# First mixing stage: keys and values of the latent heads written out once, their scores taken in pairs on the halves of the rows

## The chip, the cores and the metric

The kernel runs on one core of a Trainium2 chip. The time is the device time of one execution, in microseconds (us); a run is one such time. Three runs of the kernel before gave a median of 1361.27 us (1361.17 to 1362.48).

## The reference, cut to what matters

Two blocks are computed one after the other, each with two mixing layers and two feed-forward layers, on 256 tokens of width 1024. Only the first mixing layer, `even_mixer`, is touched. It has eight latent heads (a) and eight plain heads (b):

```python
q_a, c_kv, ..., q_b, k_b, v_b, f_in = _split(x @ w_in, EVEN_WIDTHS)
q_lat = einsum('bshd,hrd->bshr', q_a, w_uk) * 64 ** -0.5
...
la = einsum('bthr,btkr->bhtk', q_lat, c_sel) + bias     # selected keys, causal
oa = einsum('bhtk,btkr->bthr', softmax(la), c_sel)
o_a = einsum('bshr,hrd->bshd', oa, w_uv)
...
lb = einsum('bthd,bshd->bhts', q_b, k_b) + forget gates  # causal
ob = einsum('bhts,bshd->bthd', softmax(lb), v_b)
return concatenate([o_a, o_b]) @ w_o
```

`c_kv` has rank 128 and is shared by the eight latent heads; a head has 64 columns. The selection and the causal rule reach the scores as a mask, the position bias as a table of one skewed row block per head.

## The kernel before, in words

Every engine has a program written out in order: `even_pe` (TensorE, PE), `even_act` (ScalarE, ACT), `even_dve` (VectorE, DVE), `even_pool` and `even_sp`. Nothing is scheduled by a planner; what a loop step `i` issues, and the semaphore waits ahead of it, are in the text of these functions. Weights come in tiles of 128x2048 through three raw buffers; ACT makes a high part of each and GpSimd or DVE the rest, some tiles ahead (`act_weights`, L345, and its like). `output` (L499) multiplies the mixed rows `MS` by the last four tiles of the stage, `ev_o`; its first product is the first L460 behind the stage.

After the projections the attention is one software pipeline over `i` from -2 to 21 (L1157 to L1186 on PE, L1316 to L1343 on ACT, L1414 to L1435 on DVE). Heads 0 to 7 are the plain ones, 8 to 15 the latent ones. For head h, in this order:

- step h: PE makes the scores in bank `eS[h % 2]` (`top_pe`, L989). From the third head on it first waits for `a_ex`, the exponentials of head h-2, that held that bank. DVE takes the maxima (`top_dve`, L1011), ACT the exponentials (`soft_act`, L1027).
- step h+2: DVE takes the reciprocal of the sums and scales the rows (`normal_dve`, L1038 and L1041).
- step h+3: PE turns the three 128x128 blocks (`turn_pe`, L1000); the copy out of the bank is ACT's for even heads (L1065) and DVE's for odd ones (L1072).
- step h+4 and on: PE multiplies by the values. Plain heads go in pairs: two heads of 64 columns, side by side in one bank (`values_b`, L1204). ACT then writes the high part of the pair to `MS` (`ms_high`, L528) and DVE the rest (`ms_low`, L532).

A latent head costs more steps. `latent_query` (L1215) carries its query to rank 128 in a product with `WK`; ACT copies that to one of three buffers (L1341). `score_a` (L1226) then makes for each half of the tokens three products: the query with `CT`, the identity with the bias rows `Bh` (which adds the bias), and the bf16 identity with the mask `MB`. The result of `value_a` (L1239) has rank 128, one head at a time in bank 6; DVE copies it out (L1429); `posts_a` (L1248) multiplies two such heads by `WV`. Two transposes of `CT` (L1183) and a copy (L1435) make the token-major `CN` that `value_a` needs.

The waits that make this order matter: ACT, DVE and PE each work strictly down their text, so a wait holds all that stands behind it.

Of the kernel before, what the change touches and what calls it, by code (L numbers as in the profile page):

```python
# [173 lines left out]
def program(nc, T, out):  # L174
    with ExitStack() as ctx:
# [908 lines left out]
        QA, CN = QI, KI  # L1084
# [6 lines left out]
        QL = [R(256) for _ in range(2)] + [RR[1][:, 0:256]]  # L1091
# [7 lines left out]
        e_cn, e_ct, e_qp, e_ql, e_oa, e_po = (mark("e_" + k) for k in ("cn", "ct", "qp", "ql", "oa", "po"))  # L1099
# [14 lines left out]
        def even_pe():  # L1114

            project_first(bank[4])
            pe.wait_ge(r_pt.sem, 8)
            bias_rows_pe(range(6))
            project(ea + 1, bank[5])
            bias_rows_pe((6, 7))  # L1120
            mem_pe()
            pe.wait_ge(b_out.sem, 6)
            project(ea + 2, bank[6])
            pe.wait_ge(e_ac.sem, 1)
            pe.wait_ge(x_lo.sem, 4)
# [24 lines left out]
            acc = [[bank[0]], [bank[1]]]  # L1150
            accumulate([ev_], XS, [0, 1, 2, 3], 512, acc, no_wait, True, False)
            accumulate([ev_ + 1], XS, [4, 5, 6, 7], 512, acc, no_wait, False, True)
            pe.wait_ge(e_ac.sem, 6)
            project(eb, bank[4])
            pe.wait_ge(e_cum.sem, 8)
            pe.wait_ge(cb_in.sem, 1)
            for i in range(-2, 22):  # L1157
                if 0 <= i < 16:
                    if i == 0:
                        pe.wait_ge(e_ac.sem, 13)  # L1160
                    if i == 1:
                        pe.wait_ge(e_ac.sem, 14)
                    top_pe(i, 0, eS, lambda o, h=i: score_b(o, h) if h < 8 else score_a(o, h - 8))
                if 0 <= i - 3 < 16:
                    turn_pe(i - 3, 0, eT, eP, epairs)
                if 0 <= i - 4 < 8 and i % 2:
                    turned_pe(i - 5, 0)
                    turned_pe(i - 4, 0)
                    values_b(i - 5)
                if 8 <= i - 4 < 16:  # L1170
                    turned_pe(i - 4, 0)
                    value_a(i - 12)
                if 0 <= i - 13 < 8 and i % 2 == 0:
                    posts_a(i - 14)
                if i == 0:
                    pe.wait_ge(e_ac.sem, 12)
                    project(eb + 1, bank[7])
                if i == 3:
                    pe.wait_ge(e_ac.sem, 17)
                    project(ec, bank[7])  # L1180
                    pe.wait_ge(e_ac.sem, AT_CT)
                    for tt in range(2):
                        ins = pe.transpose(bank[6][:, 128 * tt:128 * tt + 128], CT[:, 128 * tt:128 * tt + 128], ident)  # L1183
                    ins.then_inc(e_ct.up())
                if 0 <= i - 6 < 8:
                    latent_query(i - 6)  # L1186
            output(eo, 8, ms_ready(E0, lambda k: (k + 4) % 8))
# [16 lines left out]
        def values_b(h):  # L1204

            pair_free(h // 2)
            pe.wait_ge(e_ac.sem, AT_VB)
            o = ePAIR[h // 2 % 2]
            for r in range(2):
                pe.matmul(o[64 * r:64 * r + 64, 0:256], VB[:, 64 * (h + r):64 * (h + r) + 64], ePT[r][:, 0:256], start=True, stop=False)  # L1210
            for r in range(2):
                pe.matmul(o[64 * r:64 * r + 64, 128:256], VB[:, 512 + 64 * (h + r):576 + 64 * (h + r)], ePT[r][:, 256:384],
                          start=False, stop=True).then_inc(a_va.up())

        def latent_query(h):  # L1215
            q = slice(64 * (h % 2), 64 * (h % 2) + 64)
            c = 256 * (h // 2)
            pe.wait_ge(e_ac.sem, AT_QA[h // 2] if h else 18)
            if h == 0:
                pe.wait_ge(d_wk, 16)  # L1220
            else:
                pe.wait_ge(e_ql.sem, h)
            pe.matmul(bank[7][:, 0:256], WK[q, 128 * (h // 2):128 * (h // 2) + 128], QA[q, c:c + 256], start=True,
                      stop=True).then_inc(e_qp.up())

        def score_a(o, h):  # L1226
            if h == 0:
                pe.wait_ge(d_bh, 16)
                pe.wait_ge(e_mb.sem, 3)
            pe.wait_ge(e_ql.sem, h + 1)  # L1230
            ql = QL[h % 3]
            for tt in range(2):
                a, b = esegs[tt]
                pe.matmul(o[:, a:b], ql[:, 128 * tt:128 * tt + 128], CT[:, 0:b - a], start=True, stop=False)
                pe.matmul(o[:, a:b], ident, Bh[:, 256 * h + 128 - 128 * tt:256 * h + 256], start=False, stop=False)
                last = pe.matmul(o[:, a:b], identb, MB[:, a:b], start=False, stop=True)
            return last

        def value_a(h):  # L1239
            if h == 0:  # L1240
                pe.wait_ge(e_cn.sem, 1)
            else:
                pe.wait_ge(e_oa.sem, h)
            pt = ePT[h % 2]
            pe.matmul(bank[6][:, 0:256], CN[:, 0:128], pt[:, 0:256], start=True, stop=False)
            pe.matmul(bank[6][:, 128:256], CN[:, 128:256], pt[:, 256:384], start=False, stop=True).then_inc(a_va.up())

        def posts_a(h):  # L1248

            p = 4 + h // 2  # L1250
            pair_free(p)
            if h == 0:
                pe.wait_ge(d_wv, 16)
            for r in range(2):
                pe.wait_ge(e_oa.sem, h + r + 1)
                pe.matmul(ePAIR[p % 2][64 * r:64 * r + 64, 0:256], WV[:, 64 * (h + r):64 * (h + r) + 64], OA[r], start=True,
                          stop=True).then_inc(e_po.up())

        def even_act():
# [55 lines left out]
            out_of(eb, 1, QA[:, 0:256])  # L1315
            for i in range(-2, 22):  # L1316
                if 0 <= i - 3 < 16:
                    copy_act(i - 3, 0, eT, ePT, 384)
                if 0 <= i - 4 < 8 and i % 2:
                    p = (i - 4) // 2  # L1320
                    ac.wait_ge(a_va.sem, i - 3)
                    ms_high(4 + p, ePAIR[p % 2][:, 0:256])
                if 0 <= i - 13 < 8 and i % 2 == 0:
                    p = (i - 13) // 2
                    ac.wait_ge(e_po.sem, i - 12)
                    ms_high(p, ePAIR[p % 2][:, 0:256])
                if i == 0:
                    act_weights(eb + 3)
                if i == 1:
                    ac.wait_ge(w_done, DONE[eb + 1])  # L1330
                    ac.activation(QA[:, 256:768], bank[7][:, :], ACT.Copy).then_inc(e_ac.up())
                if i == 3:
                    act_weights(ec + 2)
                if i == 4:
                    out_of(ec, 0, QA[:, 768:1024])
                if 0 <= i - 6 < 8:
                    h = i - 6
                    ac.wait_ge(e_qp.sem, h + 1)
                    if h >= 3:
                        ac.wait_ge(a_sc.sem, 8 + h - 2)  # L1340
                    ac.activation(QL[h % 3], bank[7][:, 0:256], ACT.Copy, scale=0.125).then_inc(e_ql.up())  # L1341
# [6 lines left out]
        def even_dve():  # L1348
# [65 lines left out]
            for i in range(-2, 22):  # L1414
# [6 lines left out]
                if 0 <= i - 4 < 8 and i % 2:  # L1421
                    p = (i - 4) // 2
                    ms_low(4 + p, ePAIR[p % 2][:, 0:256])
                if 0 <= i - 12 < 8:
                    h = i - 12
                    ve.wait_ge(a_va.sem, 8 + h + 1)
                    if h >= 2:
                        ve.wait_ge(e_po.sem, h - 1)
                    ve.tensor_copy(OA[h % 2], bank[6][:, 0:256]).then_inc(e_oa.up())  # L1429
                if 0 <= i - 13 < 8 and i % 2 == 0:  # L1430
                    p = (i - 13) // 2
                    ms_low(p, ePAIR[p % 2][:, 0:256])
                if i == 4:
                    ve.wait_ge(e_ct.sem, 1)
                    ve.tensor_copy(CN, bank[6][:, 0:256]).then_inc(e_cn.up())  # L1435
# [1396 lines left out]
```

## Time and profile before

| | us |
|---|---|
| median of 3 runs (lowest, highest) | 1361.27 (1361.17, 1362.48) |
| profiled execution, span from first to last instruction | 1361.3 |
| PE busy | 1337.7 (98%) |
| DVE busy | 1023.2 (75%) |
| ACT busy | 783.7 (58%) |
| pipeline of the attention on PE, first score to first output product | 81.6 to 138.35 |

The span is the profiled execution's own time; it agrees with the median of the runs. In the rows of the timeline a PE line is given by its start and its length; the ends of matmuls are modelled and overlap the next start, so that costs below are taken from start to start. "x2" after an f32 matmul of the program is its two passes.

### The profile page before, as it was taken

How to read it: one execution, taken by the hardware profiler on the slowest of the kernel's cores; microseconds unless marked ns; L12 is line 12 of the kernel's file. 1: busy time of each engine (PE TensorE's matmuls, PEld its weight loads, DVE VectorE, ACT ScalarE, POOL GpSimd, SP SyncE). 2: the span in 40 equal slices, each digit the busy share in tenths (PEclk: the TensorE clock that was granted, in tenths of full speed). 3: DMA queues.
4: the chain of work that ended last, by engine and by line, in shares of the span. 5: the costliest groups of instructions: out<-in, count | busy, mean ns of one | idle time of the engine just before them, and what ended most of it. 6: DMA issues, size and time to landing. Idle time of an engine off the chain costs nothing. (4 is left out here: it accounts for less than half of the span.)

```text
span 1361.3 us, 20748 instructions
## 1 busy us (share of the span) xinstructions
PE 1337.7 (98%) x8197; PEld 1160.3 (85%) x8197; DVE 1023.2 (75%) x1681; ACT 783.7 (58%) x1268; POOL 147.7 (11%) x131
## 2 busy tenths in 40 slices
PE   7999999999999999999999999999999999999998
PEld 7887888888898788887987888888789998888887
DVE  5866578777896788778788677666567997786765
ACT  5644266666443566554677566555557875655553
POOL 4770300000100000000000000000302224000000
PEclk9999999999999999999999999999999999999999
DMA  8623165655563455553543255555344345455551
GB/s 315 230 80 125 62 222 213 238 196 198 191 237 138 169 202 218 194 196 136 205 156 112 96 214 216 216 188 189 150 159 182 129 152 186 150 190 204 192 196 73
DMA packets 38175, 242.17 MB, mean 178 GB/s; under 512 B 4416, under 2 KB 6848, under 8 KB 10688
## 3 DMA queue, kind: packets, MB, share of 16 engines
q1 hardware_dynamic: 38080, 240.86, 48.5%
q8 instruction: 65, 1.06, 0.3%
q14 instruction: 30, 0.25, 0.1%
HBM read 236.89 MB, written 2.64 MB: 176 GB/s over the span
## 5 line engine op out<-in xcount | busy, mean ns | idle before, releaser
L319 DVE TENSOR_TENSOR wlo<-raw,whi 128x2048 fp32r<-128x2048 f32 (+1 forms) x179 | 401.2, 2246 | 102.4 <-ACT whi L296 100.4
L296 ACT ACTIVATE whi<-raw 128x2048 fp32r<-128x2048 f32 x195 | 370.5, 1904 | 83.7 <-PE ps L471 39.8
L408 PE MATMUL ps<-XS,whi 128*128 128x512 f32 x1392 | 331.7, 390 | 0.0
L408 PEld LDWEIGHTS ps<-XS,whi 128*128 128x128 f32 x1392 | 257.8, 188 | 52.1 <-issue 0.6
L460 PE MATMUL ps<-whi,MS 128*128 128x512 f32 x960 | 233.5, 391 | 0.0
L460 PEld LDWEIGHTS ps<-whi,MS 128*128 128x128 f32 x960 | 177.5, 188 | 35.9 <-issue 0.4
L413 PEld LDWEIGHTS ps<-XS,wlo 128*128 128x128 f32 x1392 | 178.5, 191 | 6.8
L413 PE MATMUL ps<-XS,wlo 128*128 128x256 f32 x1392 | 180.6, 283 | 0.0
L388 PE MATMUL ps<-XS,whi 128*128 128x256 f32 x672 | 168.0, 290 | 0.0
L389 PE MATMUL ps<-XS,whi 128*128 128x256 f32 x672 | 164.4, 284 | 0.0
L304 POOL TENSOR_TENSOR wlo<-raw,whi 128x512 fp32r<-128x512 f32 x90 | 124.2, 1410 | 195.0 <-ACT whi L296 107.0
L1540 ACT ACTIVATE ar<-ps 128x256 f32<-128x256 f32 x176 | 57.3, 377 | 146.1 <-PE ps L413 145.9
L388 PEld LDWEIGHTS ps<-XS,whi 128*128 128x128 f32 x672 | 129.6, 193 | 1.1 <-issue 0.3
L389 PEld LDWEIGHTS ps<-XS,whi 128*128 128x128 f32 x672 | 129.7, 193 | 0.4
L547 POOL TENSOR_TENSOR st<-st 128x1 f32<-128x1 f32 x24 | 16.7, 696 | 984.9 <-DVE st L724 521.5
L471 PE MATMUL ps<-wlo,MS 128*128 128x512 f32 x480 | 122.5, 389 | 0.0
L471 PEld LDWEIGHTS ps<-wlo,MS 128*128 128x128 f32 x480 | 90.1, 188 | 18.8
L1566 DVE TENSOR_TENSOR ar<-ps,ar 128x256 f32<-128x256 f32 x176 | 66.1, 418 | 43.4 <-ACT ar L1540 43.4
L395 PE MATMUL ps<-XS,wlo 128*128 128x256 f32 x672 | 88.4, 283 | 0.0
L395 PEld LDWEIGHTS ps<-XS,wlo 128*128 128x128 f32 x672 | 84.1, 192 | 0.0
L1546 ACT ACTIVATE ar<-ar,pc 128x256 f32<-128x256 f32 x88 | 40.1, 502 | 46.9 <-DVE ar L1566 46.9
L528 ACT ACTIVATE MS<-ar 128x256 fp32r<-128x256 f32 x104 | 42.2, 405 | 22.6 <-DVE ar L1595 9.6
(330 smaller groups left out, 1546.3 us busy)
## 6 DMA issues: line engine op xcount, KB each, us to landing
raw<-in_up SPq DMA_DIRECT2D x88, 1024.0 KB, 4.8
raw<-in_down SPq DMA_DIRECT2D x44, 1024.0 KB, 4.9
raw<-in_hg_t SPq DMA_DIRECT2D x16, 1024.0 KB, 4.8
raw<-in_od_t SPq DMA_DIRECT2D x8, 1024.0 KB, 5.6
raw<-in_ev_a SPq DMA_DIRECT2D x6, 1024.0 KB, 9.2
raw<-in_wa_o SPq DMA_DIRECT2D x6, 1024.0 KB, 4.9
raw<-in_hg_o SPq DMA_DIRECT2D x6, 1024.0 KB, 4.9
raw<-in_ev_o SPq DMA_DIRECT2D x4, 1024.0 KB, 5.9
```

The lines of the kernel that those rows point to most:

```text
L296: ac.activation(parts_of(m)[0][:, 0:w], raw[m % NRAW][:, 0:w], ACT.Copy).then_inc(w_hi)
L304: ins = po.tensor_tensor(lo[:, c], r[:, c], hi[:, c].bitcast(F32), ALU.subtract)
L319: ve.tensor_tensor(lo[:, c], r[:, c], hi[:, c].bitcast(F32), ALU.subtract).then_inc(w_lo_v)
L388: pe.matmul(d, hi[:, c], XS[:, k, 0:256], start=(k == 0 and i == some[0]), stop=False)
L389: pe.matmul(d, hi[:, c], XS[:, k, 256:512], start=False, stop=False)
L395: last = pe.matmul(d, lo[:, c], XS[:, k, 0:256], start=False, stop=(k == 7 and i == some[-1]))
L408: pe.matmul(banks[i][:, 0:512], hi[:, c], XS[:, k, 0:512], start=(k == 0), stop=False)
L413: last = pe.matmul(banks[i][:, 0:256], lo[:, c], XS[:, k, 0:256], start=False, stop=(k == 7))
L460: pe.matmul(accs[tt][h][:, 0:c], x, hi[:, n * j + c * h:n * j + c * h + c], start=(begin and x is sh), stop=False)
L471: ins = pe.matmul(accs[tt][h][:, 0:c], sh, lo[:, n * j + c * h:n * j + c * h + c], start=False, stop=end)
L1540: ac.activation(o[:, 256 * i:256 * i + 256], b[:, 256:512], ACT.Copy).then_inc(f_cb.up())
L1566: ins = ve.tensor_tensor(o[:, c], up_banks(k, j)[i][:, 0:256], o[:, c], ALU.add)
```

## The change

The keys and values of all latent heads are now computed once from `CT`. PE turns `WK` (four transposes ahead of the first score; ACT copies the result back over `WK`). In steps 2 and 4 `latent_keys` makes the keys of four heads each (two products of 128x256), in steps 5 and 6 `latent_values` the values of 128 tokens each (one product of 128x512). ACT copies each to `KA` or `VA`, which lie in `yb`, in steps 3, 5, 6 and 7. `latent_query`, its eight copies, the turned `CT`, `value_a`, its eight copies and `posts_a` are gone.

The scores of two latent heads are made together, every second step, by `scores_a`: the queries and keys have 64 rows each, so the two heads lie on the two halves of the rows. The four products with the identity that add the bias, and the two with the mask (now one of 128x384 per head), follow for one head and then the other. Since both banks are written in one go, it waits for the exponentials of both heads before (`a_ex` 8+h). Values are taken in pairs for all heads (`values_pair`), and the scale 0.125 moves to the copies of the queries. The loop ends two steps earlier.

```diff
@@ even_pe
+            pe.wait_ge(e_ac.sem, 10)
+            pe.wait_ge(d_wk, 16)
+            for p in range(4):
+                last = pe.transpose(bank[6][:, 128 * p:128 * p + 128], WK[:, 128 * p:128 * p + 128], ident)
+            last.then_inc(e_kv.up())
...
-            for i in range(-2, 22):
-                if 0 <= i < 16:
+            for i in range(-2, 20):
+                if 0 <= i < 8:
...
+                if 8 <= i < 16 and i % 2 == 0:
+                    scores_a(i - 8)
+                if i in (2, 4):
+                    latent_keys(i // 2 - 1)
+                if i in (5, 6):
+                    latent_values(i - 5)
                 if 0 <= i - 3 < 16:
                     turn_pe(i - 3, 0, eT, eP, epairs)
-                if 0 <= i - 4 < 8 and i % 2:
+                if 0 <= i - 4 < 16 and i % 2:
                     turned_pe(i - 5, 0)
                     turned_pe(i - 4, 0)
-                    values_b(i - 5)
-                if 8 <= i - 4 < 16:
-                    turned_pe(i - 4, 0)
-                    value_a(i - 12)
-                if 0 <= i - 13 < 8 and i % 2 == 0:
-                    posts_a(i - 14)
+                    values_pair(i - 5)
...
+        def latent_keys(j):
+            pe.wait_ge(e_ka.sem, 1 + j)
+            for p in range(2):
+                c = 256 * j + 128 * p
+                last = pe.matmul(bank[6][:, 256 * p:256 * p + 256], WK[:, c:c + 128], CT, start=True, stop=True)
+            last.then_inc(e_kv.up())
+
+        def latent_values(j):
+            if j == 0:
+                pe.wait_ge(e_ac.sem, 18)
+                pe.wait_ge(d_wv, 16)
+            else:
+                pe.wait_ge(e_ka.sem, 3)
+            pe.matmul(bank[7 - j][:, 0:512], CT[:, 128 * j:128 * j + 128], WV, start=True, stop=True).then_inc(e_kv.up())
+
+        def scores_a(h):
+            c = 256 * (h // 2)
+            pe.wait_ge(e_ac.sem, AT_QA[h // 2])
+            pe.wait_ge(e_ka.sem, 2 + h // 4)
...
+            pe.wait_ge(a_ex.sem, 8 + h)
             for tt in range(2):
                 a, b = esegs[tt]
+                for r in range(2):
+                    q = slice(64 * r, 64 * r + 64)
+                    pe.matmul(eS[r][:, a:b], QA[q, c + 128 * tt:c + 128 * tt + 128], KA[q, c:c + b - a], start=(tt == 0), stop=False)
             for r in range(2):
+                for tt in range(2):
+                    a, b = esegs[tt]
+                    pe.matmul(eS[r][:, a:b], ident, Bh[:, 256 * (h + r) + 128 - 128 * tt:256 * (h + r) + 256], start=False, stop=False)
+                pe.matmul(eS[r][:, 0:384], identb, MB, start=False, stop=True).then_inc(a_sc.up())
@@ even_act
+            ac.wait_ge(e_kv.sem, 1)
+            ac.activation(WK, bank[6][:, :], ACT.Copy).then_inc(e_ka.up())
...
+                if i in (3, 5, 6, 7):
+                    j = (3, 5, 6, 7).index(i)
+                    ac.wait_ge(e_kv.sem, j + 2)
+                    dst = KA[:, 512 * j:512 * j + 512] if j < 2 else VA[:, 512 * j - 1024:512 * j - 512]
+                    ac.activation(dst, bank[[6, 6, 7, 6][j]][:, :], ACT.Copy).then_inc(e_ka.up())
                 if 0 <= i < 16:
                     soft_act(i, 0, eS, eP, eNM, esegs)
```

On PE, in the rounds of the latent heads (L1223 is the product of `latent_query`, L1234 to L1236 are the scores of one head with bias and mask, L1000 the turns, L1210 and L1212 values). Before, two of the heads that are scored while the last plain heads are turned:

```order
L1223 MATMUL ps<-ar 128x256
L1234 MATMUL ps<-ar 128x128
L1235 MATMUL ps<-ar,cc 128x128
L1236 MATMUL ps<-ar,cb 128x128
L1234 MATMUL ps<-ar 128x256
L1235 MATMUL ps<-ar,cc 128x256
L1236 MATMUL ps<-ar,cb 128x256
L1000 MATMUL ps<-cc,ar 128x128 x3
L1223 MATMUL ps<-ar 128x256
```

Now, one whole round of two heads (L1249 are the scores on the halves, L1253 the bias, L1254 the mask, L1213 and L1215 values):

```order
L1249 MATMUL ps<-yb,ar 128x128 x2
L1249 MATMUL ps<-yb,ar 128x256 x2
L1253 MATMUL ps<-ar,cc 128x128
L1253 MATMUL ps<-ar,cc 128x256
L1254 MATMUL ps<-ar,cb 128x384
L1253 MATMUL ps<-ar,cc 128x128
L1253 MATMUL ps<-ar,cc 128x256
L1254 MATMUL ps<-ar,cb 128x384
L1000 MATMUL ps<-cc,ar 128x128 x6
L1213 MATMUL ps<-ar 64x256 x2
L1215 MATMUL ps<-ar 64x128 x2
```

Two heads' scores stand in one piece now, and the turns of two heads and one pair of values behind them, where before each head's scores were followed by a turn.

On DVE, from the last maxima of the stage on (L1011 maxima, L1038 and L1041 the scaling of a head, L1072 the copy of a turned odd head, L532 the low part of a pair), now:

```order
L1011 TENSOR_REDUCE ar<-ps 128x1 x2
L1038 RECIPROCAL ar<-ar 128x2
L1041 TENSOR_SCALAR ar<-ar 128x128
L1041 TENSOR_SCALAR ar<-ar 128x256
L532 TENSOR_TENSOR MS<-ps,MS 128x256
L1038 RECIPROCAL ar<-ar 128x2
L1041 TENSOR_SCALAR ar<-ar 128x128
L1041 TENSOR_SCALAR ar<-ar 128x256
L1072 COPY ar<-ps 128x384
```

The low part of a pair (L532) stands ahead of the scaling of the next head, and the copies of single latent heads (L1429 before) are gone from between them.

## Rows read from the trace of the kernel before

**Rows 1.** The page, part 1: busy time of each engine.
```profile
PE 1337.7 (98%) x8197; PEld 1160.3 (85%) x8197; DVE 1023.2 (75%) x1681; ACT 783.7 (58%) x1268; POOL 147.7 (11%) x131
```

**Rows 2.** Timeline of PE, first rounds: start, length, engine, line, operation, [idle before].
```profile
104.08 0.70 PE L1223 MATMUL ps<-ar 64*128 64x256 f32 x2
104.71 0.49 PE L1234 MATMUL ps<-ar 128*128 128x128 f32 x2
105.03 0.39 PE L1235 MATMUL ps<-ar,cc 128*128 128x128 f32 x2
...
105.31 0.65 PE L1234 MATMUL ps<-ar 128*128 128x256 f32 x2
105.80 0.59 PE L1235 MATMUL ps<-ar,cc 128*128 128x256 f32 x2
...
106.34 0.49 PE L1000 MATMUL ps<-cc,ar 128*128 128x128 f32 x3
...
109.02 0.49 PE L1000 MATMUL ps<-cc,ar 128*128 128x128 f32 x3
109.44 0.65 PE L1210 MATMUL ps<-ar 128*64 128x256 f32 x4
...
110.24 0.70 PE L1223 MATMUL ps<-ar 64*128 64x256 f32 x2
```

**Rows 3.** Timeline of PE, later rounds and the end of the stage.
```profile
118.99 0.60 PE L1245 MATMUL ps<-ar 128*128 128x256 f32 x2
...
119.73 0.70 PE L1223 MATMUL ps<-ar 64*128 64x256 f32 x2
...
128.62 0.49 PE L1000 MATMUL ps<-cc,ar 128*128 128x128 f32 x3
...
138.35 3.93 PE L460 MATMUL ps<-whi,MS 128*128 128x512 f32 x16
```

**Rows 4.** Timeline of PE: two waits in the steps of the plain heads.
```profile
90.88 0.49 PE L1194 MATMUL ps<-gb,ar 128*128 128x128 f32 x2 [0.79 <-ACT ar L1027]
...
98.64 0.55 PE L1000 MATMUL ps<-cc,ar 128*128 128x128 f32 x3 [1.27 <-DVE ar L1041]
```

**Rows 5.** Timeline of DVE, beside the scores of rows 2.
```profile
105.04 0.42 DVE L532 TENSOR_TENSOR MS<-ps,MS 128x256 fp32r<-128x256 f32 x1 [0.71 <-ACT MS L528]
106.54 0.62 DVE L1011 TENSOR_REDUCE ar<-ps 128x1 f32<-128x128 f32 x2 [1.08 <-PE ps L1236]
...
107.74 0.55 DVE L1072 COPY ar<-ps 128x384 f32<-128x384 f32 x1
```

**Rows 6.** Timeline of ACT: a copy of 128x512, and one round.
```profile
88.43 0.60 ACT L1331 ACTIVATE ar<-ps 128x512 f32<-128x512 f32 x1 [2.84 <-PE ps L395]
...
110.40 0.49 ACT L1065 ACTIVATE ar<-ps 128x384 f32<-128x384 f32 x1 [1.72 <-PE ps L1212]
110.79 0.38 ACT L528 ACTIVATE MS<-ps 128x256 fp32r<-128x256 f32 x1
111.05 0.39 ACT L1341 ACTIVATE ar<-ps 128x256 f32<-128x256 f32 x1
111.32 0.38 ACT L1027 ACTIVATE ar<-ps,ar 128x128 f32<-128x128 f32 x1
...
112.02 0.23 ACT L1027 ACTIVATION_READ_ACCUMULATOR ar<-ps,ar 128x1 f32 x1
```

**Rows 7.** Timeline of PE, the selection stage: two heads on the halves of the rows.
```profile
39.48 0.93 PE L1141 MATMUL ps<-ar 64*128 64x128 f32 x8 [1.61 <-ACT ar L1291]
40.34 0.39 PE L388 MATMUL ps<-XS,whi 128*128 128x256 f32 x1
```

**Rows 8.** Stretches: length, busy PE, PEld, DVE, ACT, POOL, granted clock, DMA share, GB/s.
```profile
37.90:39.40 1.50, 0.00 (x0) 0.00 (x0) 1.50 (x6) 0.98 (x2) 0.04 (x1) 1.00 0.92 385
41.00:44.50 3.50, 3.50 (x19) 3.50 (x18) 2.68 (x9) 3.31 (x4) 0.55 (x1) 0.51 1.09 387
97.20:100.20 3.00, 1.73 (x15) 1.13 (x14) 2.96 (x8) 0.73 (x5) 2.51 (x3) 1.00 0.00 0
```

More of the change, by code:

```diff
@@ L1083, in program @@
         WK, WV = R(512), R(512)
-        QA, CN = QI, KI
+        QA = QI
+        KA, VA = yb[:, 0, :], yb[:, 1, :]
         S = R(384)
@@ L1090, in program @@
         eNM = [R(8) for _ in range(4)]
-        QL = [R(256) for _ in range(2)] + [RR[1][:, 0:256]]
         ePT = [R(384) for _ in range(2)]
@@ L1098, in program @@
         e_fz, e_ab, e_ln, e_cum, e_mb = mark("e_fz"), mark("e_ab"), mark("e_ln"), mark("e_cum"), mark("e_mb")
-        e_cn, e_ct, e_qp, e_ql, e_oa, e_po = (mark("e_" + k) for k in ("cn", "ct", "qp", "ql", "oa", "po"))
+        e_kv, e_ka = mark("e_kv"), mark("e_ka")
         esegs = [(0, 128), (128, 384)]
@@ L1180, in even_pe @@
                     project(ec, bank[7])
[L1181 to L1186, printed above, removed]
             output(eo, 8, ms_ready(E0, lambda k: (k + 4) % 8))
@@ L1202, in pair_free, with values_pair @@
                 pe.wait_ge(ms_lo.sem, E0 + p - 1)
-        def values_b(h):
+        def values_pair(h):
             pair_free(h // 2)
-            pe.wait_ge(e_ac.sem, AT_VB)
-            o = ePAIR[h // 2 % 2]
+            if h < 8:
+                pe.wait_ge(e_ac.sem, AT_VB)
+            else:
+                pe.wait_ge(e_ka.sem, 5)
+            o, V, c = ePAIR[h // 2 % 2], VB if h < 8 else VA, 64 * (h % 8)
             for r in range(2):
-                pe.matmul(o[64 * r:64 * r + 64, 0:256], VB[:, 64 * (h + r):64 * (h + r) + 64], ePT[r][:, 0:256], start=True, stop=False)
+                pe.matmul(o[64 * r:64 * r + 64, 0:256], V[:, c + 64 * r:c + 64 * r + 64], ePT[r][:, 0:256], start=True, stop=False)
@@ L1211, in values_b @@
             for r in range(2):
-                pe.matmul(o[64 * r:64 * r + 64, 128:256], VB[:, 512 + 64 * (h + r):576 + 64 * (h + r)], ePT[r][:, 256:384],
+                pe.matmul(o[64 * r:64 * r + 64, 128:256], V[:, 512 + c + 64 * r:576 + c + 64 * r], ePT[r][:, 256:384],
                           start=False, stop=True).then_inc(a_va.up())
-        def latent_query(h):
-            q = slice(64 * (h % 2), 64 * (h % 2) + 64)
+        def latent_keys(j):
[4 more added lines that the diff above has]
+            last.then_inc(e_kv.up())
@@ L1219, in latent_query @@
             if h == 0:
[L1220 to L1226, printed above, removed]
+                pe.wait_ge(e_mb.sem, 3)
             if h == 0:
                 pe.wait_ge(d_bh, 16)
-                pe.wait_ge(e_mb.sem, 3)
-            pe.wait_ge(e_ql.sem, h + 1)
-            ql = QL[h % 3]
+            pe.wait_ge(a_ex.sem, 8 + h)
@@ L1232, in score_a @@
             for tt in range(2):
                 a, b = esegs[tt]
[L1234 to L1246, printed above, removed]
@@ L1314, in even_act @@
             heads_of(eb, 0, KX, 3)
-            out_of(eb, 1, QA[:, 0:256])
-            for i in range(-2, 22):
+            out_of(eb, 1, QA[:, 0:256], 0.125)
+            ac.wait_ge(e_kv.sem, 1)
+            ac.activation(WK, bank[6][:, :], ACT.Copy).then_inc(e_ka.up())
+            for i in range(-2, 20):
                 if 0 <= i - 3 < 16:
                     copy_act(i - 3, 0, eT, ePT, 384)
-                if 0 <= i - 4 < 8 and i % 2:
+                if 0 <= i - 4 < 16 and i % 2:
                     p = (i - 4) // 2
                     ac.wait_ge(a_va.sem, i - 3)
[L1322 to L1326, printed above, removed]
+                    ms_high((p + 4) % 8, ePAIR[p % 2][:, 0:256])
                 if i == 0:
@@ L1330, in even_act @@
                     ac.wait_ge(w_done, DONE[eb + 1])
-                    ac.activation(QA[:, 256:768], bank[7][:, :], ACT.Copy).then_inc(e_ac.up())
+                    ac.activation(QA[:, 256:768], bank[7][:, :], ACT.Copy, scale=0.125).then_inc(e_ac.up())
                 if i == 3:
@@ L1334, in even_act @@
                 if i == 4:
[L1335 to L1341, printed above, removed]
+                    out_of(ec, 0, QA[:, 768:1024], 0.125)
+                if i in (3, 5, 6, 7):
[3 more added lines that the diff above has]
+                    ac.activation(dst, bank[[6, 6, 7, 6][j]][:, :], ACT.Copy).then_inc(e_ka.up())
                 if 0 <= i < 16:
@@ L1413, in even_dve @@
                 ve.scalar_tensor_tensor(MB[:, a:a + 128], S[:, a:a + 128], NEG, cmb, ALU.add, ALU.add).then_inc(e_mb.up())
-            for i in range(-2, 22):
+            for i in range(-2, 20):
                 if 0 <= i < 16:
@@ L1420, in even_dve @@
                     copy_dve(i - 3, 0, eT, ePT, 384)
-                if 0 <= i - 4 < 8 and i % 2:
+                if 0 <= i - 4 < 16 and i % 2:
                     p = (i - 4) // 2
[L1423 to L1435, printed above, removed]
+                    ms_low((p + 4) % 8, ePAIR[p % 2][:, 0:256])
             dve_weights(NEXT[0])
```

12 lines of the change are left out of this document (2 added, 10 removed).

## The prediction

> **What bounds the kernel now.** I read the page first: PE is busy for 98% of the span [rows 1], so a microsecond counts where PE works without a break or waits in a chain. The change touches only the pipeline of the attention, so I then read the timelines of PE, DVE and ACT between 81 and 139 us. There are three kinds of stretch. In the steps of the plain heads PE stands still twice, for ACT's exponentials (0.79) and for DVE's scaling (1.27) [rows 4]. In the first rounds of the latent heads PE issues without a break: two heads take 110.24 - 104.08 = 6.16 us [rows 2]. From the last head's scores on, which end at 128.62, to the first output product at 138.35 there are 9.73 us [rows 3] in which the remaining heads pass through turn, copy, values, copy and posts one behind the other.
>
> All that follows is counted from that first output product. Its first tile needs only the pairs of heads already finished, and the splitting of the next weight tiles stands behind the last copy of the stage on ACT, before and after. No DMA is added, removed or moved past another, and the two small weight loads are issued far ahead. So what the first output product gains or loses, the kernel gains or loses. The sum is made against the profiled execution, whose span of 1361.3 is the median within 0.03; I subtract from 1361.27. A measurement of this kernel can tell about 0.2%, 2.7 us, from no change.
>
> **Part one: what is moved ahead of the first latent scores.** In rows 2 that score begins at 104.71; I look for its new time.
>
> - Four transposes of `WK` stand before the first score. Three take 109.44 - 109.02 = 0.42 with the switch to values behind them, so four cost about 0.5, and every later PE step starts so much later.
> - The first keys, two products of 128x256, cost 0.43 each by the bias product of that shape (105.80 to the mask's end at 106.34, less the mask's 0.11 at equal share per column). They stand just ahead of PE's wait of 0.79 for the exponentials [rows 4]: about hidden.
> - The second keys (0.86) and the first values (a product of 128x512, 2 x 0.43 = 0.86) stand ahead of the wait of 1.27 [rows 4]; two transposes of `CT` (0.28) go. At that turn, at 98.64 before, PE is 0.5 + 0.86 + 0.86 - 0.28 - 1.27 = 0.67 late, say 0.6, since a part of the transposes' 0.5 is the switch.
> - From there ACT leads. Turn 0.42; values to the start of ACT's copy 110.40 - 109.44 = 0.96; copy 0.39, high part 0.26 [rows 2, 6]; then, new, the copy of the second keys, 0.60 by the row at 88.43 [rows 6]. That ends at 98.64 + 0.6 + 2.6 = 101.9, and the second values product, which writes the same bank, waits for it. Then 0.86, two turns of 0.42, one plain head's scores of 0.9 (a latent head's 1.63 from 104.71 to 106.34 without the bias products) and the next values: ACT copies at 105.5, writes the high part, copies the last values (0.60 again) and only then makes the exponentials of head 7, 0.93 from 111.32 to 112.25 [rows 6]. These end at 107.7.
>
> Here is the wait that the change adds: `scores_a` writes both banks, so it needs head 7's exponentials, not head 6's. Behind it on PE stand the turns of heads 5 and 6, which need nothing from it. The two `latent_query` products between (0.63 each, 104.08 to 104.71) are gone, but PE only waits in their place. First latent scores at 107.7 instead of 104.71: **3.0 late**.
>
> **Part two: a round of two heads.** PE's own work for the scores: the four products on the halves; bias 0.23 + 0.43 and mask 0.16 per head, 0.82 (105.03 to 105.31 and 105.80 to 106.34 [rows 2]). The four products have a near row, the selection stage's pair on the halves, 40.34 - 39.48 = 0.86 [rows 7], and it is the same shape; I take 0.86. It lies between 0.81, one head's two products as if the second were free (105.03 - 104.71 and 105.80 - 105.31), and 1.62, both heads one after the other. Together 2.50, against 2 x (0.63 + 1.63) = 4.52 before. With two turns and a pair of values (0.80, 109.44 to 110.24) PE has some 4.1 us of work in a round where it had 6.16.
>
> But the round is no longer PE's. The Trainium skill (TensorEngine Tiling (Array Packing), Key Properties) lets tiles of the array work in parallel and says that a change of tiling mode drains the engine. By that alone a pair would cost one head's 0.81, and 4 x 0.05 = 0.2 us less in all; the row of 0.86 has both effects in it and decides.
>
> The chain of a round, since one text orders each engine: the first head's scores land with DVE after 0.86 + 0.82 and the hand-over, 106.54 - 106.34 = 0.20: 1.88. DVE takes its maxima and scales the head two before: 107.74 - 106.54 = 1.20. Only then comes the copy of the odd head that PE turned meanwhile, 0.55 [rows 5]. The values of that pair wait for it: 0.96 to ACT's copy, copy 0.39, high part 0.26 and, behind these on ACT, the second head's exponentials, 0.93 [rows 6]. Sum 6.17, with two hand-overs not in these rows 6.3. Then the next pair may be scored. Three rounds lie between the first pair's scores and the last pair's: 18.9, so that the last pair begins at 126.6. **PE idles some 2 us of each round**, and a round is no faster than two heads were.
>
> **Part three: the tail.** From the last pair on: 1.88 + 1.20 + 0.55 to the copy's end, values begin at 3.7. 0.96, copy 0.39, high part 0.38; DVE's low part, 0.42, stands ahead of the next scaling, which is 1.20 - 0.62 = 0.58; copy 0.55, values 0.96, copy 0.39, high part 0.38, low part 0.42, the last odd head's copy 0.55, values 0.80. That is 10.5, 10.6 with hand-overs: 126.6 + 10.6 = 137.2. What left this stretch is `value_a`, 119.73 - 118.99 = 0.74 a head [rows 3], the eight copies of DVE (about the 0.42 of a 128x256 row of rows 5) and the posts, at most a pair of values each. ACT loses eight copies of 0.39 and gains five of 0.60, about even.
>
> **Sum:** 137.2 against 138.35 is 1.1 us sooner, 1360.2. Unknown sizes: the pair of score products from -0.05 to +0.76, four times; the late start and the hand-overs 0.5 each way, the tail 0.4. From 1358.6 to about 1364.
>
> **The clock.** In the selection stage PE stood still for 1.5 us, with the clock at 1.00, worked for one pair and some projection, and from 41.0 to 44.5 the granted clock was 0.51, the 1.2 GHz level, with PE busy throughout [rows 7, 8]. After the stretch from 97.2 to 100.2, with 1.73 of 3.00 us busy, it did not fall [rows 8]. The new rounds lie between: a wait of 2.5 us before the first pair, then about 2 of 6.3 in each. Where PE works without a break one fall costs half of 3.5, 1.7; in a round PE holds 3.9 of the chain's 6.3, so about 1.0. One fall is as likely as none, so the forecast is 1360.2 to 1361.2; I name 1360.6.
>
> **Rivals.**
>
> - *The clock falls in every round.* The first wait, three rounds and the tail: 4 x 1.0 + 1.7 = 5.7 on 1360.2 gives 1365.9, slower. It passes +2.7 from 3.8 us of falls on, four of the five. For it: the waits are longer than the 1.61 of rows 7. Against it: the stretch at 97.2, much like a round, kept its clock. The Trainium skill (TensorE: Matmul & The Clock Gate, HAM oscillation) tells of a kernel whose short bursts between waits each started cold; by that rule this rival is the case, and rows 8 show one stretch for it and one against. Chance 0.20.
> - *PE's work decides after all.* If the chain of copies were slack, the stage would shrink by PE's saving: per pair 2.0 of scores and 2 x 0.74 + 0.48 - 0.80 = 1.2 of values and posts, 12.8 in all, less 0.5 + 4 x 0.86 - 0.28 = 3.7 added: 9.1, 1352. Against it: the chain follows from the texts, and rows 4 show PE waiting in just that way. Chance 0.07.
> - *The halves do not run side by side*, so the change does not do what it says: 1.62 a pair, 4 x 0.76 = 3.0 on 1360.2, 1363.2. Against it: rows 7 have eight passes in 0.86. Chance 0.05.
>
> **How the numbers follow.** The forecast has 0.63, 0.05 is left for what I did not see. Faster by over 0.2% (below 1358.5): the second rival and 0.03 of the forecast, 0.10. Slower by over 0.2% (above 1364.0): most of the first rival's several falls, 0.13, and 0.04 of the rest, 0.17. The same: 0.73. The range leaves out the second rival and the worst half of the first: 1358.3 to 1364.4.
>
> **What would show it.** Right: the first pair's scores begin near 107.7 behind an exponential, rounds of 6.1 to 6.4 us with PE idle about 2, the first output product near 137. Wrong: rounds near 4 us (the chain is slack), a pair's products near 1.6, or the granted clock at 0.5 in several rounds.

## The result and the profile after

| | before | changed |
|---|---|---|
| median of 8 runs each (lowest, highest), us | 1362.10 (1360.87, 1363.12) | 1366.22 (1364.24, 1368.29) |
| ratio | | 1.0031 [1.0021, 1.0041] |
| profiled execution: span, us | 1361.3 | 1363.2 |
| from the first product of the attention pipeline to the first output product, us | 56.74 | 58.82 |

The change makes the kernel slower by 4.1 us [2.9, 5.6], outside the range of the prediction and more than the 0.2% that the prediction counted as no change. Below, "the stage" is the stretch of the last row, and its tail is the part from the last pair of heads on. A run's time is about 1.3 us above the span of its own profile (1364.49 against 1363.2 here).

The page of the changed kernel, part 1, beside [rows 1]:

```profile
PE 1331.9 (98%) x8171; PEld 1155.4 (85%) x8171; DVE 1017.9 (75%) x1672; ACT 782.8 (57%) x1265; POOL 148.0 (11%) x131
```

PE is busy for 5.8 us less than before, and the time is longer: PE's work was not what this stage waited for. The timeline of PE shows where the saving went (L1249 are the scores on the halves, L1253 the bias, L1000 the turns, L460 the first output product; the first line is the turning of `WK`, with which the pipeline now begins):

```profile
80.54 0.60 PE L1158 MATMUL ps<-cc,ar 128*128 128x128 f32 x4
...
106.57 0.93 PE L1249 MATMUL ps<-yb,ar 64*128 64x128 f32 x8 [2.29 <-ACT ar L1027]
107.42 0.92 PE L1253 MATMUL ps<-ar,cc 128*128 128x128 f32 x4
...
108.34 0.82 PE L1253 MATMUL ps<-ar,cc 128*128 128x128 f32 x4
...
109.88 0.55 PE L1000 MATMUL ps<-cc,ar 128*128 128x128 f32 x3 [0.23 <-DVE ar L1041]
...
113.04 0.93 PE L1249 MATMUL ps<-yb,ar 64*128 64x128 f32 x8 [1.77 <-ACT ar L1027]
...
125.98 1.65 PE L1249 MATMUL ps<-yb,ar 64*128 64x128 f32 x8 [1.77 <-ACT ar L1027]
...
139.36 0.97 PE L460 MATMUL ps<-whi,MS 128*128 128x512 f32 x3
```

Where [rows 2] have PE issuing without a break, each pair of heads now begins behind a wait for ACT's exponentials: 2.29 us before the first pair, 1.77 or 1.78 before each of the others. A round takes 113.04 - 106.57 = 6.47 us; two heads took 6.16. The last pair's products take 1.65 where the others take 0.93. The granted clock of the stretches goes with it (columns as in [rows 8]; the first is one round, the second lies in the tail):

```profile
106.50:113.00 6.50, 4.47 (x32) 3.12 (x32) 3.29 (x12) 2.48 (x10) 0.00 (x0) 1.00 1.00 416
...
125.50:132.20 6.70, 6.22 (x24) 4.58 (x24) 1.64 (x6) 1.25 (x6) 0.00 (x0) 0.51 0.00 0
```

In the round PE is busy for 4.47 of 6.50 us at a clock of 1.00, the 2.4 GHz level. Behind the last wait, from 125.5 to 132.2, the granted clock is 0.51, the 1.2 GHz level; such a stretch is called a fall below. The stage before had no such stretch: from 60 to 138 its granted clock was 1.00, and the one in [rows 8] lies ahead of that, at 41.0.

DVE and ACT show the chain that PE waits for. DVE, beside [rows 5]: the maxima of the first head, the scaling of the head two before, and behind these the copy of the odd head.

```profile
108.55 0.62 DVE L1011 TENSOR_REDUCE ar<-ps 128x1 f32<-128x128 f32 x2 [2.96 <-PE ps L1254]
...
109.27 0.55 DVE L1041 TENSOR_SCALAR ar<-ar 128x128 f32<-128x128 f32 x2
109.74 0.55 DVE L1072 COPY ar<-ps 128x384 f32<-128x384 f32 x1
```

ACT, beside [rows 6]: a copy of the unfolded values ahead of head 7's exponentials, and the second head's exponentials of a round behind the copy and the high part:

```profile
105.02 0.61 ACT L1335 ACTIVATE yb<-ps 128x512 f32<-128x512 f32 x1
105.50 0.38 ACT L1027 ACTIVATE ar<-ps,ar 128x128 f32<-128x128 f32 x1
...
111.33 0.49 ACT L1065 ACTIVATE ar<-ps 128x384 f32<-128x384 f32 x1 [1.21 <-PE ps L1215]
111.71 0.38 ACT L528 ACTIVATE MS<-ps 128x256 fp32r<-128x256 f32 x1
111.97 0.37 ACT L1027 ACTIVATE ar<-ps,ar 128x128 f32<-128x128 f32 x1
```

DVE stood idle for 2.96 us before the maxima and ACT for 1.21 before its copy: within a round all three engines wait for one another in turn.

### The profile page after: what moved, and what is told of

Its sections match the earlier page's. It is cut to its first block and busy times, and to the rows that moved or that the text cites. A ratio compares the mean times of both kernels' runs of the same rounds, so it can differ in the third digit from the quotient of the medians.

```text
span 1363.2 us, 20659 instructions
## 1 busy us (share of the span) xinstructions
PE 1331.9 (98%) x8171; PEld 1155.4 (85%) x8171; DVE 1017.9 (75%) x1672; ACT 782.8 (57%) x1265; POOL 148.0 (11%) x131
## 5 line engine op out<-in xcount | busy, mean ns | idle before, releaser
L460 PE MATMUL ps<-whi,MS 128*128 128x512 f32 x960 | 233.5, 391 | 0.0
L460 PEld LDWEIGHTS ps<-whi,MS 128*128 128x128 f32 x960 | 177.6, 188 | 35.5 <-DVE MS L532 0.3
```

The lines of the kernel that those rows point to most:

```text
L460: pe.matmul(accs[tt][h][:, 0:c], x, hi[:, n * j + c * h:n * j + c * h + c], start=(begin and x is sh), stop=False)
```

## The experiments

Two theories stood against each other. **Clock:** without falls of the clock the change would be about even, as the sum said, and the measured 4.1 us are falls that the new waits let in. **Chain:** the sum itself is wrong, and the chain of waits is longer than it said. All edits start from the changed kernel, and every ratio is to the kernel before.

### Idle products in PE's waits

PE fills its waits with products that nobody reads (bf16 identity with `MB` into a bank that is free then): 12 before the first pair, 9 in each round, 12 in the tail.

```diff
+                filler({7: 12, 9: 9, 11: 9, 13: 9, 16: 6, 18: 6}.get(i, 0))
...
+        def filler(n):
+            if n:
+                pe.wait_ge(e_ka.sem, 4)
+                pe.wait_ge(e_mb.sem, 3)
+            for _ in range(n):
+                pe.matmul(bank[7][:, 0:384], identb, MB, start=True, stop=True)
```

> The changed kernel with idle work added: behind the values in the steps where PE then waits, bf16 products of the identity with the mask into a bank that nobody reads (12 ahead of the first latent pair, 9 in each of the three rounds, 6 twice in the tail; 128x384, 0.16 us each), so that PE works through most of its waits. If the fall of the granted clock is what made the change slower than forecast: clock 1.00 from the first latent pair to the first output product, that product 2 to 3 us sooner after the loop's start than the 58.8 us of the changed kernel's profile, and the median near 1362. If the chain of waits alone is the cause: rounds of 6.5 us as before, no gain, the median near 1366 or a little later.

Measured: 1361.73 us (11 runs), ratio to before 0.9996 [0.9987, 1.0005]. More work on PE made the kernel 4.5 us faster by the medians, and 4.8 by the two ratios (1.0031 and 0.9996), whose intervals do not meet. PE's timeline:

```profile
105.72 0.93 PE L1257 MATMUL ps<-yb,ar 64*128 64x128 f32 x8 [0.23 <-ACT ar L1027]
...
112.19 0.93 PE L1257 MATMUL ps<-yb,ar 64*128 64x128 f32 x8 [0.20 <-ACT ar L1027]
...
125.13 0.93 PE L1257 MATMUL ps<-yb,ar 64*128 64x128 f32 x8 [0.20 <-ACT ar L1027]
...
135.86 3.92 PE L460 MATMUL ps<-whi,MS 128*128 128x512 f32 x16
```

The stage as one stretch, from the first turn of `WK` to the first output product:

```profile
79.70:135.86 56.16, 53.15 (x374) 38.49 (x372) 29.24 (x99) 27.47 (x91) 11.08 (x9) 1.00 0.22 92
```

The round is 6.47 as without the idle products, so they cost the chain nothing, and the granted clock of the stage is 1.00. The tail is 135.86 - 125.13 = 10.73, where the changed kernel had 139.36 - 125.98 = 13.38. So this execution shows the change without falls: 56.16 against 56.74 before, 0.6 sooner.

### The changed kernel, three more executions

No edit; each execution was profiled.

> The changed kernel as it is, one more profiled execution. The first profile of it shows one fall of the granted clock in the stage (from 125.5 to 132.2), and the time is 4.5 us above that of the kernel with idle products. Theory (several falls per execution): of this and the two other looks most show two or more stretches with the granted clock near 0.5 between the first pair and the first output product, at differing places, and the way from the first transposes of WK to the first output product is 56.2 (the kernel with idle products) plus 1.2 to 1.6 for each 3.4 us of such a stretch. Rival (the time is lost after the stage): the stage stays at 56 to 59 and what follows the first output product takes over 1225 us.

> As the first of the three looks: theory, two or more stretches with the granted clock near 0.5 inside the stage, at other places than in the other looks, and the stage longer than 56.2 by 1.2 to 1.6 for each; rival, a stage of 56 to 59 and over 1225 us after it.

> As the first of the three looks: theory, two or more stretches with the granted clock near 0.5 inside the stage, at other places than in the other looks, and the stage longer than 56.2 by 1.2 to 1.6 for each; rival, a stage of 56 to 59 and over 1225 us after it.

Times of 1367.34, 1368.68 and 1369.84: two of the three are longer than any of the eight runs of the result, so these need not be typical of it. Stretches of the first: the stage, and the two places at the lower level:

```profile
80.50:139.82 59.32, 47.51 (x322) 35.93 (x320) 29.35 (x99) 27.51 (x91) 11.13 (x9) 0.94 0.22 88
106.50:110.00 3.50, 3.47 (x16) 2.49 (x17) 0.25 (x2) 0.00 (x0) 0.00 (x0) 0.57 1.00 407
127.50:130.80 3.30, 3.27 (x13) 2.28 (x14) 0.00 (x0) 0.00 (x0) 0.00 (x0) 0.50 0.00 0
```

The same of the second:

```profile
81.89:141.13 59.24, 47.58 (x322) 35.92 (x320) 29.24 (x99) 27.47 (x91) 11.00 (x9) 0.94 0.22 88
108.00:111.40 3.40, 3.40 (x15) 2.38 (x16) 0.12 (x1) 0.00 (x0) 0.00 (x0) 0.53 1.00 417
128.60:131.90 3.30, 2.98 (x12) 2.04 (x13) 0.00 (x0) 0.17 (x2) 0.00 (x0) 0.51 0.00 0
```

And of the third:

```profile
83.26:142.54 59.28, 47.58 (x322) 36.14 (x321) 29.32 (x99) 27.51 (x91) 11.03 (x9) 0.94 0.22 88
110.50:114.00 3.50, 3.50 (x15) 2.68 (x14) 1.25 (x6) 0.92 (x4) 0.00 (x0) 0.52 1.01 426
117.20:120.60 3.40, 3.30 (x14) 2.31 (x15) 0.00 (x0) 0.00 (x0) 0.00 (x0) 0.53 0.02 7
```

Each has exactly two falls in the stage, the first two at the first and the last pair, the third in the first and the second round, with PE busy throughout each of them. The stage is 59.24 to 59.32, 3.1 above the 56.16 without falls. What one costs stands in PE's timeline of the first (the second line is the bias of the second head):

```profile
106.53 1.28 PE L1249 MATMUL ps<-yb,ar 64*128 64x128 f32 x8 [2.29 <-ACT ar L1027]
...
109.50 1.25 PE L1253 MATMUL ps<-ar,cc 128*128 128x128 f32 x4
...
114.59 0.93 PE L1249 MATMUL ps<-yb,ar 64*128 64x128 f32 x8 [1.77 <-ACT ar L1027]
...
121.06 0.93 PE L1249 MATMUL ps<-yb,ar 64*128 64x128 f32 x8 [1.77 <-ACT ar L1027]
```

114.59 - 106.53 = 8.06 with a fall, 121.06 - 114.59 = 6.47 without: **1.6 us a fall**; the other five falls of these three executions cost 1.5 to 1.6, by the same reckoning against 6.47 or 10.73. The first profile's single one of double length cost 13.38 - 10.73 = 2.65. The theory holds for the stage. But the rival has a part too: behind the first output product these three took 1226.2, 1226.3 and 1226.0 us, against 1223.8 in the first profile and 1222.95 before. In the first of the three that part has a fall of its own (the granted clock is 0.57 from 1175.0 to 1179.0); in the other two, and in the two profiles compared with, it has none but in the last 3 us of the span. There PE stands idle for 11.7 and 12.4 us in these two, against 9.8 before and 9.9 in the first profile.

### Which waits let the clock fall

Idle products in the rounds alone, and in the first wait and the tail alone (each shown against the kernel with all of them):

```diff
-                filler({7: 12, 9: 9, 11: 9, 13: 9, 16: 6, 18: 6}.get(i, 0))
+                filler({9: 9, 11: 9, 13: 9}.get(i, 0))
```

> The changed kernel with idle work in the three rounds alone (9 products of 128x384 each), none ahead of the first latent pair and none in the tail. If every long wait can let the clock fall: part of the gain of the full idle work, between 1362 and 1366, about 1364, with falls left at the first pair or in the tail. If the rounds' waits are what lets it fall: the whole gain, 1362. If only the wait of 2.3 us ahead of the first pair does: no gain, 1366.

```diff
-                filler({7: 12, 9: 9, 11: 9, 13: 9, 16: 6, 18: 6}.get(i, 0))
+                filler({7: 12, 16: 6, 18: 6}.get(i, 0))
```

> Idle products only before the first pair (12) and in the tail (12), none in the three rounds. Theory (each wait can let the clock fall, and each fall costs 1.2 to 1.6): the rounds' share of the 4.5 us stays. With idle products in the rounds alone the kernel took 1363.2, so they saved 3.0 there and 1.5 more came from the two ends; here I expect 1366.2 - 1.5 = 1364.7, between 1363.5 and 1365.5, with granted clock near 0.5 in one or more rounds. Rival (one fall, wherever it lands, and the next waits are then harmless): the fall only moves, and the time stays at 1365.5 to 1367.

In the rounds alone: 1363.23 us (11 runs), 1.0010 [1.0001, 1.0019]. Its profile has one fall, at the first pair, behind the longest wait that was left, 2.29 us (a stretch):

```profile
107.50:111.00 3.50, 3.50 (x15) 2.48 (x16) 0.03 (x1) 0.00 (x0) 0.00 (x0) 0.51 0.95 396
```

At the ends alone: 1364.44 us (8 runs), 1.0021 [1.0011, 1.0032]. That is the theory's number, and the savings of the two, 3.0 and 1.8 against 1366.22, add up to the 4.5 as nearly as the runs can tell. But the profile, of an execution of 1365.83, shows no share by place: still two falls, at the second and the last pair, whose waits had no idle products, and a stage as long as in the three executions above (stretches):

```profile
81.66:140.96 59.30, 51.44 (x347) 38.23 (x345) 29.36 (x99) 27.52 (x91) 11.14 (x9) 0.94 0.21 88
114.50:117.90 3.40, 3.40 (x17) 2.50 (x14) 0.79 (x4) 0.17 (x1) 0.00 (x0) 0.56 0.28 113
128.60:131.90 3.30, 3.21 (x13) 2.22 (x14) 0.00 (x0) 0.00 (x0) 0.00 (x0) 0.50 0.00 0
```

So the time looks like a sum over places, and the falls do not: in the three executions they changed places by themselves. In both profiles here each fall stands behind a wait that was left uncovered, and with all waits covered there was none. Whether covering one wait moves a fall to another, one profile of each kernel does not show.

### Less work on PE: the bias of one head of each pair left out

Both kernels leave out the bias of the heads concerned. The first leaves it out for the second head of each pair; the other leaves it out for the first head, with the idle products of the first experiment in place.

```diff
-                for tt in range(2):
+                for tt in range(2) if r != 1 else ():
```

> The bias products of the second head of each latent pair are left out (their scores lack the bias): 0.66 us less PE work in each of four pairs. If the round is the chain over the first head's scores, DVE and ACT: the rounds stay at 6.4 to 6.5 us, PE only waits longer, and the clock falls as often or more: median 1365 to 1368. If PE's work decides: 0.66 us less a round, the median 1363.5.

```diff
-                for tt in range(2):
+                for tt in range(2) if r else ():
```

> The kernel with the idle work (e1_filler) and without the bias products of the first head of each latent pair (their scores lack the bias). If the chain of a round goes through the first head's scores and not through PE's whole work: 0.66 us less a round, rounds of 5.8 us where leaving out the second head's bias left 6.47, and about 2.6 us less in the whole, the median near 1359. If PE's work or the number of products decided, both heads' bias would have to count alike, and a round would stay at 6.47.

Second head's bias out: 1369.32 us (5 runs), 1.0047 [1.0035, 1.0060]. Nothing is gained; the time is even above the 1365 to 1368 that I expected. PE's timeline:

```profile
109.17 1.20 PE L1249 MATMUL ps<-yb,ar 64*128 64x128 f32 x8 [2.29 <-ACT ar L1027]
...
116.79 1.65 PE L1249 MATMUL ps<-yb,ar 64*128 64x128 f32 x8 [1.77 <-ACT ar L1027]
...
124.73 0.93 PE L1249 MATMUL ps<-yb,ar 64*128 64x128 f32 x8 [1.78 <-ACT ar L1027]
...
128.04 0.55 PE L1000 MATMUL ps<-cc,ar 128*128 128x128 f32 x3 [0.88 <-DVE ar L1041]
...
131.19 0.93 PE L1249 MATMUL ps<-yb,ar 64*128 64x128 f32 x8 [1.77 <-ACT ar L1027]
```

The undisturbed round is 131.19 - 124.73 = 6.46, as with the bias; what PE saves is added to its wait for DVE (0.88 where it was 0.23). Two rounds have falls, 7.62 and 7.94 long. First head's bias out:

```profile
107.35 0.93 PE L1257 MATMUL ps<-yb,ar 64*128 64x128 f32 x8 [0.23 <-ACT ar L1027]
...
113.07 0.93 PE L1257 MATMUL ps<-yb,ar 64*128 64x128 f32 x8 [0.20 <-ACT ar L1027]
```

The round is 113.07 - 107.35 = 5.72, 0.75 less, and the time 1358.2 us (10 runs), 0.9973 [0.9964, 0.9982]. The same two products cost nothing at the second head and their whole time at the first: the chain runs through the first head's scores.

### One half of the change at a time

Unfolded keys and values kept, each latent head scored alone into its own bank (`score_a`, not shown, has the products of one head of `scores_a` and no wait for the second bank):

```diff
-                if 0 <= i < 8:
+                if 0 <= i < 16:
...
-                    top_pe(i, 0, eS, lambda o, h=i: score_b(o, h))
-                if 8 <= i < 16 and i % 2 == 0:
-                    scores_a(i - 8)
+                    top_pe(i, 0, eS, lambda o, h=i: score_b(o, h) if h < 8 else score_a(o, h - 8))
...
```

> The keys and values are still written out once, but a latent head is scored alone, in its own step and its own bank, as in the kernel before (its two products on 64 rows, bias, mask): one part of the change undone. If the round is long because a pair needs both banks free: two heads take 4.7 to 5.0 us instead of 6.5, PE idles under 0.5 us of them, the clock stays up, and the median is 1355 to 1358. If PE's own work decides: the lost pairing costs some 0.8 us a pair, and the median is 1367 to 1370.

Pairs kept, but the pairs take turns in two sets of banks (6 and 7, 0 and 1), so that a pair waits only for exponentials one pair further back:

```diff
+        eSX = lambda i: [bank[6], bank[7]] if i >= 8 and (i - 8) // 2 % 2 == 0 else eS
...
-            pe.wait_ge(a_ex.sem, 8 + h)
+            if h == 0:
+                pe.wait_ge(e_ka.sem, 5)
+            else:
+                pe.wait_ge(a_ex.sem, 6 + h)
...
```

> The changed kernel with two more banks for the scores: pairs of latent heads go in turn to banks 6 and 7 and to the two old ones, so that a pair waits for the exponentials of the pair two before and no longer for those of the pair just before. If that wait is the cause: rounds of 4.2 to 4.9 us instead of 6.5, the first pair about 1 us sooner, the median 1354 to 1358. If the falls of the clock come from something else: rounds near 6.5 and the median near 1366.

Heads alone: 1358.34 us (6 runs), 0.9970 [0.9959, 0.9982]. PE's timeline (L1244 are one head's products on 64 rows, L1247 its bias; two heads go from the first L1244 to the third):

```profile
105.16 0.92 PE L1244 MATMUL ps<-yb,ar 64*128 64x128 f32 x4
106.01 0.92 PE L1247 MATMUL ps<-ar,cc 128*128 128x128 f32 x4
...
107.43 0.92 PE L1244 MATMUL ps<-yb,ar 64*128 64x128 f32 x4
...
110.42 0.92 PE L1244 MATMUL ps<-yb,ar 64*128 64x128 f32 x4
```

Two heads take 5.26 us, more than the 4.7 to 5.0 expected; PE does not wait in the rounds, and the clock does not fall in the stage. Two sets of banks: 1358.30 us (7 runs), 0.9968 [0.9957, 0.9979]. PE's timeline:

```profile
106.39 0.93 PE L1254 MATMUL ps<-yb,ar 64*128 64x128 f32 x8 [1.49 <-ACT yb L1340]
...
111.02 0.93 PE L1254 MATMUL ps<-yb,ar 64*128 64x128 f32 x8
...
120.27 0.93 PE L1254 MATMUL ps<-yb,ar 64*128 64x128 f32 x8
...
131.00 1.20 PE L460 MATMUL ps<-whi,MS 128*128 128x512 f32 x4
```

The round shrinks from 6.47 to 4.63 and the wait in front of it is gone. Both times lie just above the 1358 expected at most. So the saving of the unfolded keys is real, and the wait for both heads' exponentials ate it.

### Both repairs together

On the two sets of banks (and, beside it, on heads alone): the copies of the latent values go from ACT to DVE, in steps 5 and 6, and the low part of a pair comes one step later on DVE, behind the copy that PE waits for.

```diff
-                if i in (3, 5, 6, 7):
+                if i in (3, 5):
@@ even_dve
+                if i in (5, 6):
+                    ve.wait_ge(e_kv.sem, i - 1)
+                    ve.tensor_copy(VA[:, 512 * (i - 5):512 * (i - 5) + 512], bank[7 if i == 5 else 6][:, :]).then_inc(e_kd.up())
-                if 0 <= i - 4 < 16 and i % 2:
+                if 0 <= i - 5 < 16 and i % 2 == 0:
...
```

> The kernel with the four banks for scores (e3_banks), with the copies of the latent values moved from ACT to DVE (where it waits, in steps 5 and 6), and with DVE's low part of a pair one step later, behind the next head's scaling and copy. If the late start comes from the copies that stand ahead of the exponentials on ACT, the first pair begins 1 to 1.5 us sooner after the loop's start than there (25.2 us); if the tail is the chain worked out, it is 1 to 1.7 us shorter; the median 1355 to 1356.5. If neither: 1358 as there.

> The kernel with the latent heads scored alone (e2_single), with the same two moves: the copies of the latent values on DVE and the low part of a pair one step later. Its first latent head never waited for ACT's copies long, its rounds are PE's own work (5.2 us), so only the tail should gain: 1 to 1.7 us, the median 1356.5 to 1357.5. If the moves cost DVE more than they give: 1358 or later.

Two sets of banks: **1353.84 us** (5 runs), 0.9946 [0.9934, 0.9959], the best of all and below the 1355 to 1356.5 expected. PE's timeline, and the stage as one stretch:

```profile
102.87 0.93 PE L1255 MATMUL ps<-yb,ar 64*128 64x128 f32 x8
...
116.74 0.93 PE L1255 MATMUL ps<-yb,ar 64*128 64x128 f32 x8
...
126.27 2.11 PE L460 MATMUL ps<-whi,MS 128*128 128x512 f32 x8
```

```profile
79.20:126.27 47.07, 44.26 (x322) 33.77 (x320) 29.96 (x101) 26.50 (x89) 11.09 (x9) 1.00 0.27 111
```

The first pair starts without a wait, and the tail is 126.27 - 116.74 = 9.53 instead of 10.73. Heads alone with the same two moves: 1356.40 us (5 runs), 0.9965 [0.9952, 0.9977]. With both repairs the pairs' stage is 126.27 - 79.20 = 47.07 long, that of single heads 128.96 - 79.94 = 49.02; without them, pairs took 56.16 even without falls, and single heads without the two moves 132.10 - 81.49 = 50.61.

## Why the prediction was wrong

- **Part one held.** From the start of the pipeline to the first latent scores: 104.71 - 81.61 = 23.10 before, 106.57 - 80.54 = 26.03 after, 2.93 late where I had 3.0, behind head 7's exponentials as said.
- **Part two held.** The pair's products take 107.42 - 106.57 = 0.85, the row of 0.86. One head on half the rows, scored alone, takes just as long: its first row at 105.16 is followed by the bias at 106.01. So the second head's products cost no time here. The Trainium skill (TensorEngine Tiling (Array Packing), Key Properties) says that tiles work in parallel, and these traces agree. PE waits some 2 us a round (1.77 and 0.23). The round is 6.47, not 6.3: three times 0.17 late.
- **Part three held** where the clock did: 10.73 against 10.6.
- **The sum held within 0.5:** -1.1 predicted without falls, -0.6 in the stage (56.16 against 56.74), and a time with idle products that cannot be told from before's.
- **The clock is the step that failed**, twice over. "One fall is as likely as none": the four profiles of the changed kernel show two, two, two and one of double length. "In a round ... about 1.0": it is 1.6, because the fall begins with the pair's scores, where PE leads the chain; I took PE's share of the round as if falls lay anywhere in it (and took that share as 3.9, where my own sum had 4.1). From the pair's first product to the second head's bias, the first head's part, it was 109.50 - 106.53 = 2.97 with a fall and 108.34 - 106.57 = 1.77 without, so 1.20 of the 1.6 stands there. Together the falls cost 2.7 to 3.2 us in these profiles, where I had at most 1. The row from 97.2 to 100.2 [rows 8], on which I set the rival's chance to 0.20, was one wait in one execution, and such a row cannot bear a rate for five waits.
- **"What the first output product gains or loses, the kernel gains or loses"** did not hold to the microsecond either. Against the 56.74 of before, the stages of heads alone, two sets of banks and the two kernels with both repairs are 6.1, 6.9, 9.7 (banks) and 7.7 (heads alone) us shorter; their medians are only 4.3, 4.4, 7.5 and 4.9 below that of the runs of before that each was compared with (1362.67 for the first two, 1361.32 for the others). The changed kernel's stage is 2.1 to 2.6 longer and its time 4.1. So about 2 us are lost outside the stage, also where nothing falls inside it. The two kernels with idle products in all the waits show no such loss (stage -0.6 and -3.6, time -0.9 and -3.1). Each comparison sets one profile against medians that are known to 1 or 2 us; why it is so stays open.
- **The rival "the clock falls in every round"** had the cause and the side, but not the count: two of the five places, at 1.6, not five at about 1.1. That its 1365.9 is near the 1366.22 is luck, since a good part of the measured loss lies outside the stage. The Trainium skill (TensorE: Matmul & The Clock Gate, HAM oscillation) has each burst behind a wait start cold; here the traces agree for one or two of the starts behind a wait in an execution and not for the others.
- **The other two rivals** are out: rounds near 4 us did not come while the waits were there (4.63 us without them), and the halves do run side by side.
- **The basis** was read too simply: a span of 1361.3 belongs to a time of about 1362.6, not to the median of 1361.27, although the two numbers agree. That alone would have moved the forecast to 1361.9 and the top of the range to 1365.7, still below 1366.22.

What stays open: the stage accounts for 58.82 - 56.74 = 2.1 up to 59.32 - 56.74 = 2.6 of the measured 4.1 [2.9, 5.6]. The rest must lie outside it, and falls do not account for all of it. The granted clock that is listed for every run, over its whole span and to three digits, averages 0.9959 over the eight runs of the changed kernel (0.995 to 0.997; the three further executions had 0.993 and 0.994) and 0.9975 to 0.9979 over the three groups of runs of before with which the experiments were compared. As an estimate, if every lost share cost its whole time (in the stage a fall of 3.4 us at half clock, 1.7 us lost, cost 1.5 to 1.6), falls anywhere in the execution would cost 0.0016 to 0.0020 of 1362 us, 2.2 to 2.7. What follows the stage took 1222.95 before and 1223.8 to 1226.3 in four executions of the changed kernel; among the other kernels here it took 1222.7 (heads alone) to 1226.7 (second head's bias out), and 1226.0 with two sets of banks, without any fall in the stage. It differs by 2.4 us between executions of one and the same kernel, so that one profile of before cannot say whether the change has a part in it. That was not tried.

## What to carry to other kernels

When work is taken from an engine that is nearly always busy, ask what it will wait for then: here a wait for two banks instead of one turned a saving into idle time, and a second set of banks gave it back. Price new waits on TensorE with the clock in mind, by several executions: here the idle time could be filled without lengthening the chain, but what started behind it could run at half clock just where the chain needed it. Before a shared bank or a copy is moved, walk the order of every engine and put what somebody waits for ahead of what nobody waits for.

## What the runs showed that I had not expected

Idle products, 51 of them, made the kernel 4.5 us faster, and leaving out eight real ones, the second heads' bias, made no round shorter. The falls are no fixed property of a place: four executions of one kernel had them at the first and the last pair (twice), at the first and the second, and at the last alone. And falls come in the stages ahead too, at changing places: the profile of before has one, from 41.0 to 44.5 [rows 8], and the pipeline began anywhere from 79.20 to 83.26, so that lengths are counted from its own start.
